# Moving the sample group's short branch and its gate from tile 0 into tiles 1 and 2 of the mixer

### What does this kernel compute?

```python
h = modulate(rmsnorm(x, norm_mix), sh2, sc2)
z, xbc, dt_raw, sc_b, sc_c, sc_h, gate_ssd, gate_sc = _split(h @ w_in, [...])
...                                       # SSD branch: conv, scan, norm -> y
y_ssd = y @ w_out_ssd
# short gated convolution branch
u, new_buf_sc = causal_dwconv(sc_c * sc_h, buf_sc, sc_conv_w)
y_sc = (sc_b * u) @ w_out_sc
merged = jax.nn.sigmoid(gate_ssd) * y_ssd + jax.nn.sigmoid(gate_sc) * y_sc
x = x + g2[:, None, :] * (merged @ w_o)
```

### What does the change do?

The sample's groups `sc`, `sh`, `sb`, `gs`, `os` leave tile 0's third part. The first three stand in the SSD output and output projection parts of tile 1, one feature block after each half and each `wo` pair; `gs` and `os` stand likewise in tile 2. They ask for weight blocks of their own: 12 in tile 1 and 8 in tile 2 per layer, each used for feature block 0 of a pair at one place and for block 1 at the next. The sample's product copy alternates between two buffers, its convolution works in a part of the first scan buffer instead of the gate buffers, and its two taps run together ahead of the product with `sb`. Background steps in tile 0's third part are placed at one group each where it was two, and those of the last parts of tiles 0 to 2 count the tile's own groups.

```diff
+    def sample_short(self, l, k, m):
+
+        kinds = {1: (("sc", C_SCC), ("sh", C_SCH), ("sb", C_SCB)), 2: (("gs", C_GSC), ("os", B_OSC))}.get(k, ())
+        if m % 2 == 0:
+            self.sblocks = [self.mix(l, k, c, m // 2) for kind, c in kinds]
+        for (kind, c), n in zip(kinds, self.sblocks):
+            self.group(kind, l, SMP, m, n, m % 2, self.pick(kind, SMP, m % 2))
...
-        tl = [0, SMP] if k == 0 else [k]
-        u = len(tl)
+        tl = [k]
+        u = 1
...
             self.gated(l, k, half, "gd", "od", self.mix(l, k, C_GSSD, half), self.mix(l, k, B_OSSD, half), tl)
+            self.sample_short(l, k, half)
...
                     self.group("wo", l, q, 2 * half + cc, n, cc, self.pick("wo", q, cc))
+            self.sample_short(l, k, 4 + half)
+        cd = [s["i"] for s in self.S[d0:] if s["k"] == k]
...
+        if k == 2:
             self.put(d0, "csss", l)
...
-        uc = 2 if k == 0 else 1
+        uc = 1
...
+    s_u = [E_t[0][:].rearrange("p a b -> p (a b)")[:, 512 * i:512 * i + 288] for i in range(2)]
...
-                if m > 0:
-                    ac.wait_ge("shm", AT["sh", l, k, m - 1])
-                ac.acopy(s_tmp[0][:], pb(s["bank"], 128), "scc", i)
+                if m > 1:
+                    ac.wait_ge("shm", AT["sh", l, k, m - 2])
+                ac.acopy(s_tmp[m % 2][:], pb(s["bank"], 128), "scc", i)
...
-                pv = p_sg[m % 2][:, 128:288].rearrange("p (b t) -> p b t", t=10)
+                pv = s_u[m % 2][:, 128:288].rearrange("p (b t) -> p b t", t=10)
...
-                    ve.wait_ge("ast", (l, 0))
+                    ve.wait_ge("mt", ((l, 1, 3), 1))
...
-            if s["kind"] == "gs" and s["m"] < 2 and k in (0, SMP):
-                ac.wait_ge("sb", AT["sb", l, SMP, 7])
...
+                if k == SMP:
+                    short_tap(l, k, m, 1)
+                    short_tap(l, k, m, 2)
+                elif m % 2 == 0:
                     short_tap(l, k, m + 1, 1)
```

More of the change, by code:

```diff
@@ L320, in tile @@
             self.put(c0 + (25 + 2 * j) * u, *it)
-        self.put(d0 + 2 * v, "st", (l,) + nid, 5)
-        self.put(d0 + 3 * v, "rs", (l,) + nid, 5)
+        self.put(cd[2] if k < 3 else d0 + 2 * v, "st", (l,) + nid, 5)
+        self.put(cd[3] if k < 3 else d0 + 3 * v, "rs", (l,) + nid, 5)
         for j, it in enumerate(self.applies(l, *nid)):
-            self.put(d0 + (14 + j if k < 3 else 8 + 2 * j), *it)
+            self.put(cd[14 + j] if k < 3 else d0 + 8 + 2 * j, *it)
         if k < 3:
@@ L331, in tile @@
                     self.put(d0 + 1, "lda", l, b)
-                o = d0 + 2 + 22 * j // n
+                o = 2 + 22 * j // n
                 if j == 2 and n > 5:
[L334 to L339, removed]
+                    self.put(cd[o + 3], "lda", l, b + 3)
+                self.put(cd[o - 2], "qa", l, b)
+                self.put(cd[o], "qb", l, b)
+                self.put(cd[min(o + 1, 23)], "qc", l, b)
+                self.put(cd[min(o + 2, 23)], "qd", l, b)
+                self.put(cd[min(o + 4, 23)], "qe", l, b)
         else:
@@ L679, in build_program @@
         EXT.append(dict(m1=alloc(f"m1_{l}", [128, 8, 512], BF16, at=b0), vT=alloc(f"vT_{l}", [128, 8, 512], BF16, at=b0 + 8192),
-                        m1s=alloc(f"m1s_{l}", [128, 8, 128], BF16, at=b0 + 16384), vTs=alloc(f"vTs_{l}", [128, 8, 128], BF16, at=b0 + 24576),
+                        m1s=alloc(f"m1s_{l}", [128, 8, 128], BF16, at=b0 + 16384), vTs=alloc(f"vTs_{l}", [128, 8, 128], BF16, at=b0 + 18432),
                         xbcs=alloc(f"xbcs_{l}", [128, 16, 128], BF16, at=b0 + 16384), csx=alloc(f"csx_{l}", [128, 16, NS, 3], F32, at=b0 + 8192),
@@ L1174, in conv_in @@
                 ac.wait_ge("yn", ((l, k - 1, 3), 1))
+                if k == 2:
+                    ac.wait_ge("sb", AT["sb", l, SMP, 7])
             elif l == 1:
@@ L1237, in short_h @@
             if k == SMP:
-                ub = p_sg[m % 2]
+                ub = s_u[m % 2]
                 pv = ub[:, 128:288].rearrange("p (b t) -> p b t", t=10)
@@ L1561, in short_m @@
                 else:
-                    ve.wait_ge("ast", (l, 0))
+                    ve.wait_ge("mt", ((l, 1, 3), 1))
                 ve.wait_ge("scc", AT["sc", l, k, m])
                 ve.wait_ge("psh", i)
-                ve.tt(pv[:, :, 2:10], seq3(s_tmp[0][:]), seq3(ps), ALU.mult, "shm", i)
+                ve.tt(pv[:, :, 2:10], seq3(s_tmp[m % 2][:]), seq3(ps), ALU.mult, "shm", i)
                 return
@@ L1574, in short_tap @@
             if k == SMP:
-                A = seq3(p_sg[m % 2][:, 0:128])
-                pv = p_sg[m % 2][:, 128:288].rearrange("p (b t) -> p b t", t=10)
+                A = seq3(s_u[m % 2][:, 0:128])
+                pv = s_u[m % 2][:, 128:288].rearrange("p (b t) -> p b t", t=10)
                 ww = vecsT[:, m, V_SCW(l, d):V_SCW(l, d) + 1]
@@ L1595, in short_b @@
             l, k, m, i = s["l"], s["k"], s["m"], s["i"]
-            u = p_sg[m % 2][:, 0:128] if k == SMP else p_u[m % 2][:]
+            u = s_u[m % 2][:, 0:128] if k == SMP else p_u[m % 2][:]
             v = (EXT[l]["vTs"] if k == SMP else EXT[l]["vT"])[:, m, :]
@@ L1725, in dve_program @@
                 l, k, m = s["l"], s["k"], s["m"]
-                if m % 2:
+                if m % 2 and k != SMP:
                     short_tap(l, k, m - 1, 1)
                 short_m(s)
-                if m % 2:
+                if m % 2 and k != SMP:
                     short_tap(l, k, m - 1, 2)
@@ L1733, in dve_program @@
                 l, k, m = s["l"], s["k"], s["m"]
-                if m % 2 == 0:
+                if k == SMP:
+                    short_tap(l, k, m, 1)
+                    short_tap(l, k, m, 2)
+                elif m % 2 == 0:
                     short_tap(l, k, m + 1, 1)
```

### What did one profiled run look like?

One profiled execution on the slowest core, in us unless ns is written; L12 is line 12 of the kernel. 1 busy time (PEld: TensorE's weight loads), 2 busy tenths in 40 slices (PEclk: granted clock), 3 DMA queues, 4 the chain that ended last, 5 costly groups with the idle time before them and its releaser, 6 DMA issues.

```text
span 3649.0 us, 59770 instructions; the slowest of 8 cores (3626.0 to 3649.0 us)
## 1 busy us (share of the span) xinstructions
PE 3490.2 (96%) x22207; PEld 1760.2 (48%) x22207; DVE 1728.4 (47%) x3538; ACT 1492.6 (41%) x2634; POOL 808.2 (22%) x988
## 2 busy tenths in 40 slices
PE   5999999899999999999999999998999999999998
PEld 2545445544444455554445544455444444555443
DVE  3332226758586843323223222376677776432333
ACT  4221206656565653213213112266575756431222
POOL 1110110443434340101101101024252525200000
PEclk9999999999999999999999999999999999999999
DMA  8898995676666556868746667444858564554353
GB/s 157 151 138 151 145 153 148 175 227 216 209 215 190 169 129 128 137 104 136 130 83 126 125 125 143 89 144 126 258 183 245 183 197 141 131 100 87 57 123 86
DMA packets 139493, 543.83 MB, mean 149 GB/s; under 512 B 17712, under 2 KB 19408, under 8 KB 137168
## 3 DMA queue, kind: packets, MB, share of 16 engines
q0 software_dynamic: 54560, 230.81, 39.0%
q1 hardware_dynamic: 84656, 309.20, 26.0%
HBM read 717.43 MB, written 91.05 MB: 222 GB/s over the span
## 4 chain that ended last, share of the span: by engine, by line
PE 74%; DVE 9%; ACT 8%; DMA 5%; issue 4%; POOL 1%; DVEq 0%; SPq 0%; POOLq 0%; ACTq 0%
PE psum L515 74%; DMA ws<-ffn_w_gu 4%; ACT E L512 1%; ACT Rb L512 1%; DVE n_tmp L503 1%; ACT L512 1%; DVE E L503 1%; DVE MT L494 1%; ACT y_sq L512 1%; DVE sT L494 1%; DVE psum L494 1%; ACT psum L512 1%; ACT n_tmp L512 1%; DVE yg L503 1%; DVE yg L494 1%
## 5 line engine op out<-in xcount | busy, mean ns | idle before, releaser
L515 PE MATMUL psum<-P,ws 128*128 128x512 bf16 x5120 | 1152.8, 382 | 35.9 <-DMA ws<-ffn_w_gu 17.4
L515 PE MATMUL psum<-Q,ws 128*128 128x512 bf16 x5120 | 1144.3, 381 | 21.7 <-DMA ws<-ffn_w_gu 6.8
L515 PEld LDWEIGHTS psum<-P,ws 128*128 128x128 bf16 x5120 | 494.4, 98 | 614.3 <-issue 64.2
L515 PEld LDWEIGHTS psum<-Q,ws 128*128 128x128 bf16 x5120 | 493.5, 98 | 593.0 <-issue 35.6
L494 DVE TENSOR_TENSOR hid<-f_sg,psum 128x512 bf16<-128x512 f32 (+1 forms) x440 | 266.9, 607 | 907.8 <-PE psum L515 861.9
L515 PE MATMUL psum<-hid,wdq 128*128 128x512 bf16 (+1 forms) x3520 | 651.0, 347 | 0.0
L512 ACT ACTIVATE f_sg<-psum 128x512 f32<-128x512 f32 (+1 forms) x440 | 233.3, 531 | 818.3 <-PE psum L515 818.1
L515 PEld LDWEIGHTS psum<-hid,wdq 128*128 128x128 bf16 x3520 | 314.1, 98 | 330.0 <-issue 0.4
L503 DVE SCALAR_TENSOR_TENSOR x<-psum,modT,x 128x512 f32<-128x512 f32 x192 | 143.9, 750 | 464.5 <-PE psum L515 464.4
L494 POOL TENSOR_TENSOR E<-t_ac,Rb 128x512 f32<-128x512 f32 x136 | 140.6, 1058 | 360.5 <-DVE t_de L494 334.8
L512 ACT ACTIVATE n_tmp<-x 128x512 f32<-128x512 f32 x216 | 133.6, 624 | 210.0 <-DVE x L503 176.6
(11 more groups left out here) (212 smaller groups left out, 3544.5 us busy)
## 6 DMA issues: line engine op xcount, KB each, us to landing
ws<-wscr SPq DMA_DIRECT2D x336, 512.0 KB, 4.8
ws<-ffn_w_gu POOLq DMA_DIRECT2D x176, 512.0 KB, 9.8
wdq<-ffn_w_down POOLq DMA_DIRECT2D x64, 704.0 KB, 8.3
ws<-w_ada POOLq DMA_DIRECT2D x72, 512.0 KB, 7.2
Rb<-ascr SPq DMA_DIRECT2D x64, 512.0 KB, 5.3
wscr<-w_in POOLq DMA_DIRECT2D x50, 512.0 KB, 13.2
xscr<-x SPq DMA_DIRECT2D x32, 512.0 KB, 7.8
x<-xscr SPq DMA_DIRECT2D x32, 512.0 KB, 8.5
```

The source lines that it names most:

```text
L515: self.put(self.e.matmul(out, lhsT=lhsT, rhs=rhs, start=start, stop=stop), name, key)
```

### What were the times without the change?

| | before |
|---|---|
| median of 3 runs | 3652.38 us (3651.09 to 4073.54) |
| profiled execution, its time | 3650.56 us |
| its span, slowest core | 3649.0 us (cores 3626.0 to 3649.0) |
| busy: TensorE / weight load | 96% / 48% |
| busy: VectorE / ScalarE / GpSimd | 47% / 41% / 22% |
| chain that ended last | TensorE 74%, VectorE 9%, ScalarE 8%, DMA 5%, issue 4% |
| DMA | 543.83 MB, mean 149 GB/s |

### Faster or slower?

New time over old: 1.0234, so slower.

The kernel got slower. It takes 3741.46 us (median of 4 runs, lowest 3734.3) where the kernel before takes 3652.48 us (median of 4). The ratio of the two is 1.0234, 95% interval 1.0219 to 1.0248. (Each kernel also had one run over 4000 us, with the four cores of one die at a lower clock; the ratio leaves those out.)

The account below looks back on a forecast made before the run. The prediction took TensorE to bound the kernel nearly everywhere except tile 0's third part. It summed 3652.4 - 20 (tile 0's idle) + 13 (held buffers) + 3 (sample's own waits) = 3648 us, range 3628 to 3675.

Parts of the forecast that it names:

- The work that leaves tile 0: Tile 0's third part: without the sample's groups, TensorE's idle falls from 15.1 to about 5 us, 20 us gained in all.
- The small term for the sample's own waits at the new places: Sample's groups at their new places: some of their own waits move along, perhaps 1 to 2 us a layer, 3 summed.
- Bandwidth: 20 weight blocks a layer loaded again, 40 in all; DMA should stand it, share 0.72 in tile 1's last part.
- the price of the held buffers: Tile 1's ring, gd's third half and first wo block: about 3.2 us twice, 6.5 us a layer, 13 in all.
- The strongest way to the other side: Pinned ring stalls at every half of both tiles, ten times 3.2 us a layer; tile 0 keeps half its idle: 3706 us.
- the small count: Ring stalls counted at two places a layer in tile 1, about 3.2 us each, at most small ones in tile 2.

### Why was the prediction wrong?

**Main cause.** The change is 2.3% slower because the sample's weight blocks stay in the five-buffer ring from one half to the next. The next prompt block then gets its buffer only when the sample's second place has been computed, and TensorE waits for the load: 27 waits, 66.2 us together, where the kernel before had one of 0.7 us. With 40 extra loads in the same two tiles and the sample's groups at the same places, but nothing held (half of these groups then take other weights, and the blocks are asked for one half later), the waits on blocks were 5.6 to 9.2 us and the kernel took 1.0024 of the time before; held, it takes 1.0234.

**The work that leaves tile 0: right in kind, too large.** The prediction took the idle time of tile 0's third part from 15.1 to about 5 us a layer, a gain of 20 us. The waits on the sample's own steps, from which it argued, did vanish (28.8 us over both layers). But with the extra loads left out and nothing held, the kernel gained only 0.2%, about 7 us. Waits on MT, a step of the SSD scan on VectorE, grew from 2.6 to 13.9 us in total, and TensorE's waits between 600 and 745 us, around that part in layer 0, fell only from 16.0 to 10.3 us. The prediction took tile 1 for its measure, but tile 0 runs five chunks of the scan in that part, with the sample's, and tile 1 four; that this is the reason is argued, not tested. The small term for the sample's own waits at the new places, 3 us in the sum, came out at 1.9 us on its product in the kernel without the extra loads.

**Bandwidth: right in the mean, not in bursts.** The prediction said that the DMA would stand 20 more loads a layer, and gave them no term of their own. By the kernel with the loads and nothing held, they cost about 0.4%, some 16 us with an uncertainty of about 10, and most of the loss is not theirs. But where the held buffers bunch the loads, they do wait for each other, as the third wait below shows.

**The step that failed: the price of the held buffers, "3.2 us twice, 6.5 us a layer, 13 in all".** The mechanism and the first two places of a layer were right: in layer 0's tile 1 TensorE waits 4.13 us ahead of the third pair of feature blocks of the SSD output's gate (gd) and 5.90 us ahead of the first block of the output projection (wo), and with the holding alone, without any loads, 3.92 and 3.82 us at the same places. In layer 1 the same two places cost 6.87 and 5.64 us:

```profile
2783.97 6.66 PE L527 MATMUL psum<-Q,ws 128*128 128x512 bf16 x24 [6.87 <-DMA ws<-wscr]
...
2809.38 5.87 PE L527 MATMUL psum<-m,ws 128*128 128x512 bf16 x16 [5.64 <-DMA ws<-wscr]
```

So the four waits that the prediction priced at 13 us took 22.5, and the other 23 waits, which it had at nothing, 43.7. Two things were missed.

First, the count and the length. The prediction counted two buffers in tile 1, "at most small" waits in tile 2, and for each one the landing time of a lone load, 4.8 us. But the queue issues in order. While one load waits for its buffer, all behind it wait too: from 930 to 1012 us, around the last part of layer 0's tile 1, its longest wait for TensorE is 14.5 us, against 6.3 us before the change and 6.3 or 6.4 in the three kernels in which nothing is held (8.2 us in the one that holds without loads). Then several loads leave close together and share the engines: five of them, issued between 986 and 993 us, landed after 10.5 us in the median. So a third wait of 6.45 us falls on the sample's own blocks in the output projection, though their buffers came free about 11 us before the blocks were used, and layer 0's tile 2 waits 12.6 us in five waits.

Second, the clock. The prediction had no term for it. In stretches of tile 1 around the long waits the granted clock of TensorE was 0.74 to 0.77, which is an average of its two levels, 1.2 and 2.4 GHz. Here is tile 2, layer 0, after the change: the eight matmuls behind the wait take 3.46 us, eight of the same shape a little later 1.89.

```profile
1168.59 3.46 PE L527 MATMUL psum<-P,ws 128*128 128x512 bf16 x8 [3.21 <-DMA ws<-wscr]
...
1172.85 1.89 PE L527 MATMUL psum<-P,ws 128*128 128x512 bf16 x8
```

Over the span TensorE's busy time rises by 35.0 us for the same 22207 matmuls. Most of that stands beside waits on blocks (granted clock 0.85 from 930 to 1012 us and 0.89 from 2740 to 2820, where it was 1.00 before), but not all: from 600 to 745 us, in layer 0's tile 0, there is no such wait, and the granted clock is 0.96 where it was 1.00. There the sixteen matmuls behind the wait of 3.69 us on MT take 6.08 us instead of 3.62. Nor is the clock's price a fixed share of the waits: the kernel that holds without extra loads has 30.5 us of waits on blocks, and its busy time is only 6.7 us above that of the kernel before. The length of a wait alone does not tell either. Eight prompt matmuls behind a wait of 2.00 us took 3.27 us in the kernel before; after the change the sample's eight behind a wait of 4.16 us took 0.61 us, their time at full clock, and only the next eight 1.01.

The Trainium skill, page "TensorE: Matmul & The Clock Gate", section "HAM oscillation — how this bites in real kernels", tells of a kernel in which the wait for a DMA lets the array be throttled, so that the "next K-tile starts cold". The Trainium skill gives the two levels, 1.2 and 2.4 GHz, on the same page, Part 1, section "What's actually happening". This trace agrees: 3.46 against 1.89 us, and it happens although the kernel as a whole keeps TensorE 94% busy.

**The strongest way to the other side was the one that came, in size.** The prediction named it, ten waits of 3.2 us a layer with tile 0 keeping half of its idle time, gave it 3706 us, and left it out of its range. Its 64 us of waits are close to the 66.2 measured, though by other counts: 27 waits of 2.5 us in the mean over both layers, and not twenty of 3.2. That agreement is in part luck. What it lacked was mainly the clock's 35 us, on the way to 3741 us. The range was drawn around the small count, although the prediction had itself read that three of five buffers are held.

Not tried: a placement of the scan's steps in tile 0 that takes the MT waits away, and more buffers in the ring. With both blocks of a pair computed at one place and all 40 loads, most of the loss is recovered (1.0061 of the time before); its waits include 15.4 us on the sample's steps on VectorE, the product and the m1s.

### What carries over to other kernels?

In a ring with loads issued in order, the price of an extra block can be how long it keeps its buffer, counted in uses of other blocks, more than its bytes: here 40 loads cost 0.4%, and the same loads with held buffers 2.5%. So a block that serves two places is better used at both before the ring comes round. When such a hold is found in a plan, walk the ring through every half, with the queue blocked behind each held buffer, instead of pricing the first hit by the landing time of one load. And add a term for the clock: long waits on TensorE can slow the matmuls behind them. Here that was 35.0 us of busy time beside 66.2 us of waits on blocks with the change, and 6.7 us beside 30.5 with the holding alone.

### What did the runs show of the hardware that was not expected?

Loads that leave close together arrive late together: in the 14 us from 988 to 1002 the DMA engines were 0.88 busy at 237 GB/s, and a sample block that could be issued around 988 was used only at 998.57. The five block loads issued from 986 to 993 us took 10.5 us to land in the median, while the median load of this kernel lands in 5.1 us.

The clock reacts to single waits in a kernel of 3.7 ms that is otherwise busy: the mean granted clock of the slowest core went from 0.991 to 0.981 with the change, and was 0.991 when the extra loads were left out and nothing was held. Not only the sum of the waits counts: from 600 to 745 us, in layer 0's tile 0, TensorE waited 16.0 us before the change, 2.6 us at the longest, at a granted clock of 1.00; after it 10.4 us, 3.7 us at the longest, at 0.96.
